# Fourteen to twenty-six seven-product slabs in the down projections of a two-block fp32 kernel, with VectorE's and ScalarE's steps around them reordered

## The edit

`SEVEN` goes from 14 slabs to 26: five in stages 0, 3, 5 and 9, four in stage 2, and two in stage 7, which had none. `PAIRED` lets some of them follow each other without a plain slab between. The token sums of a stage's fifth slab, and those of stage 7, lie in memory of `z_sb`. ScalarE makes the high part of a made slab in two halves, the first as soon as the first of three VectorE instructions of the block sums is done. VectorE makes the low part of the last tail slab ahead of the joins and not behind them.

```diff
-SEVEN = {0: (3, 5, 7), 2: (3, 5), 3: (3, 5, 7), 5: (3, 5, 7), 9: (3, 5, 7)}
+SEVEN = {0: (3, 4, 5, 6, 7), 2: (3, 4, 5, 6), 3: (3, 4, 5, 6, 7), 5: (3, 4, 5, 6, 7), 7: (3, 4), 9: (3, 4, 5, 6, 7)}
+PAIRED = (0, 1, 1, 2, 2)
...
+        def sums_place(n, i):
+            if behind_kv(n):
+                return z_raw[:, i], z_lo[:, i], z_hi[:, i]
+            if i < 4:
+                return s_raw[:, i], s_lo[:, i], s_hi[:, i]
+            return z_raw[:, i - 4], z_lo[:, i - 4], z_hi[:, i - 4]
...
         def down_order(n):
             plain = [d for d in range(FC // 2) if d not in sevens(n)]
             order = []
-            for d in sevens(n):
-                order += [plain.pop(0), d]
+            for i, d in enumerate(sevens(n)):
+                if len(order) - i <= PAIRED[i]:
+                    order.append(plain.pop(0))
+                order.append(d)
             return order + plain
...
                 if k in SUMS_OF:
-                    act.wait_ge(b_sums, SUMS_OF[k] + 1)
-                else:
-                    act.wait_ge(arrived[slot], 32 * loads_to(k))
+                    act.wait_ge(b_sums, 2 * SUMS_OF[k] + 1)
+                    nc.scalar.activation(w_hi[:, slot, 0:1024], raw[:, slot, 0:1024], ACT.Copy)
+                    act.wait_ge(b_sums, 2 * SUMS_OF[k] + 2)
+                    nc.scalar.activation(w_hi[:, slot, 1024:SLAB], raw[:, slot, 1024:SLAB], ACT.Copy).then_inc(high_ready, 1)
+                    return
+                act.wait_ge(arrived[slot], 32 * loads_to(k))
...
                     if sevens(n):
-                        split_to(first_slab[n + 1] - 2)
+                        split_to(first_slab[n + 1] - 1)
                         act.wait_ge(slab_used, last_seven(n))
...
-                step(nc.vector.tensor_tensor(made[:, 0:2, :], b[:, 0:3:2, :], b[:, 3:4, :].to_broadcast([P, 2, 512]), ALU.subtract))
+                nc.vector.tensor_tensor(made[:, 0:2, :], b[:, 0:3:2, :], b[:, 3:4, :].to_broadcast([P, 2, 512]), ALU.subtract).then_inc(b_sums, 1)
+                dve.wait_ge(b_sums, 2 * SUMS_OF[k + 1] + 1)
...
                         dve.wait_ge(h_ready, 2 * FT * f + 2 * j + 2)
+                        if behind_kv(n) or sevens(n).index(j) >= 4:
+                            dve.wait_ge(xT_ready, 4 * (inputs_before(n) + 1))
...
                     if sevens(n):
-                        split_to(first_slab[n + 1] - 2)
-                        dve.wait_ge(slab_used, last_seven(n))
+                        split_to(first_slab[n + 1] - 1)
                         shared_products(n, 0.5)
```

More of the change, by code:

```diff
@@ L81, in two_block_kernel @@
         x_sb = sb("x_sb", [P, NT, D])
+        z_raw, = layer_memory([("z_raw", [P, 2, 4, P], F32)])
+        z_lo, z_hi = layer_memory([("z_lo", [P, 2, 4, P], F32R), ("z_hi", [P, 2, 4, P], F32R)])
         z_sb = sb("z_sb", [P, NT, D])
@@ L119, in two_block_kernel @@
             ("tmp", [P, 512], F32), ("o_norm", [P, 2, S], F32)])
-        n_seven = max(map(len, SEVEN.values()))
-        _, s_raw = layer_memory([("s_raw_pad", [P, 96], F32), ("s_raw", [P, n_seven, 4, P], F32)])
-        _, s_lo, s_hi = layer_memory([("s_pad", [P, 96], F32), ("s_lo", [P, n_seven, 4, P], F32R), ("s_hi", [P, n_seven, 4, P], F32R)])
+        _, s_raw = layer_memory([("s_raw_pad", [P, 96], F32), ("s_raw", [P, 4, 4, P], F32)])
+        _, s_lo, s_hi = layer_memory([("s_pad", [P, 96], F32), ("s_lo", [P, 4, 4, P], F32R), ("s_hi", [P, 4, 4, P], F32R)])
         P1, P5, P6, P7 = bank[0], bank[5], bank[1], bank[4]
+        def sums_place(n, i):
[4 more added lines that the diff above has]
+            return z_raw[:, i - 4], z_lo[:, i - 4], z_hi[:, i - 4]
         ms_of = [o_norm[:, 0, :], gain[:, 2, 0:S]]
@@ L1156, in feature_tile @@
                             act.wait_ge(s_made, seven_before[n] + i + 1)
-                            nc.scalar.activation(s_hi[:, i], s_raw[:, i], ACT.Copy).then_inc(s_high, 1)
+                            s, _, hi = sums_place(n, i)
+                            nc.scalar.activation(hi, s, ACT.Copy).then_inc(s_high, 1)
                         act.wait_ge(slab_used, s0 + 2 * j + 2)
@@ L1227, in split @@
                 if k in BLOCKS_OF:
[L1228 removed]
+                    dve.wait_ge(b_sums, 2 * SUMS_OF[k + 1] + 2)
                 dve.wait_ge(high_ready, k + 1)
@@ L1289, in shared_products @@
                 step(onto(rest, p1.unsqueeze(1).to_broadcast([P, 2, 512])))
-                nc.vector.scalar_tensor_tensor(out=right, in0=P5[:].unsqueeze(1).to_broadcast([P, 2, 512]), scalar=-1.0 if has_ln(n) else -factor,
-                                               in1=right, op0=ALU.mult, op1=ALU.add)
+                step(nc.vector.scalar_tensor_tensor(out=right, in0=P5[:].unsqueeze(1).to_broadcast([P, 2, 512]),
+                                                    scalar=-1.0 if has_ln(n) else -factor, in1=right, op0=ALU.mult, op1=ALU.add))
             def layer_norm(n, tt, factor):
@@ L1890, in feature_tile @@
                             dve.wait_ge(s_high, seven_before[n] + i + 1)
-                            nc.vector.tensor_tensor(s_lo[:, i], s_raw[:, i], s_hi[:, i].bitcast(F32), ALU.subtract).then_inc(s_ready, 1)
+                            s, lo, hi = sums_place(n, i)
+                            nc.vector.tensor_tensor(lo, s, hi.bitcast(F32), ALU.subtract).then_inc(s_ready, 1)
                         split_to(s0 + 2 * j + 1 + LEAD)
                     def token_sums(j):
-                        s, a = s_raw[:, sevens(n).index(j)], [[h[:, c, tt * P:(tt + 1) * P] for c in range(2)] for tt in range(NT)]
+                        s, _, _ = sums_place(n, sevens(n).index(j))
+                        a = [[h[:, c, tt * P:(tt + 1) * P] for c in range(2)] for tt in range(NT)]
                         dve.wait_ge(h_ready, 2 * FT * f + 2 * j + 2)
+                        if behind_kv(n) or sevens(n).index(j) >= 4:
+                            dve.wait_ge(xT_ready, 4 * (inputs_before(n) + 1))
                         nc.vector.tensor_tensor(s[:, 2, :], a[0][0], a[1][0], ALU.subtract)
@@ L2305, in combined @@
                         def combined(m):
-                            return s_hi[:, i, m, :], s_lo[:, i, m, :]
+                            _, lo, hi = sums_place(n, i)
+                            return hi[:, m, :], lo[:, m, :]
                         own = [(P1, tokens(0, 0), 0), (Y[0][0], tokens(1, 0), 1), (Y[0][1], combined(3), 2)]
```

## The program it belongs to

```python
def first_block(x, ...):
    for l in range(1):
        x = layer_norm(alpha * x + 0.5 * swiglu(x, ...), ...)
        x = layer_norm(alpha * x + hybrid_mixer(x, ...), ...)
        x = layer_norm(alpha * x + 0.5 * swiglu(x, ...), ...)
    return x

def swiglu(x, w_gate, w_up, w_down):          # 1024 -> 2816 -> 1024
    return (jax.nn.silu(x @ w_gate) * (x @ w_up)) @ w_down

def second_block(x, ...):
    h = x
    for layer in range(2):
        h = h + 0.5 * _swiglu(_rmsnorm(h, ...), ...)
        hn = _rmsnorm(h, ...)
        h = h + (_short_conv(hn, ...) if layer < 1 else _nsa(hn, ..., *shared))
        h = h + 0.5 * _swiglu(_rmsnorm(h, ...), ...)
        if layer == 0:
            shared = _shared_kv(h, ...)
    return h
```

## Baseline

| What | Value |
|---|---|
| median of three runs | 1590.94 us |
| the profiled execution's own time, and its span | 1590.62 us, 1588.9 us |
| TensorE (PE) busy | 1581.3 us, 100% |
| VectorE (DVE) busy | 1138.0 us, 72% |
| ScalarE (ACT) busy | 831.8 us, 52% |
| DMA, all queues | 291.23 MB, mean 183 GB/s |
| chain that ended last | PE 95%, DVE 3%, ACT 1% |
| seven-product slabs | 14: three in stages 0, 3, 5, 9, two in stage 2 |

### One profiled run, no edit

The page is one execution under the profiler, slowest core; times in us unless marked ns, Lnnn a source line. Parts: engine busy times, 40 slices in busy tenths (PEclk is TensorE's granted clock), DMA queues, the critical chain, the costliest instruction groups (busy, mean ns, idle before and its releaser), DMA issues.

```text
span 1588.9 us, 21336 instructions
## 1 busy us (share of the span) xinstructions
PE 1581.3 (100%) x8746; PEld 1360.9 (86%) x8746; DVE 1138.0 (72%) x1384; ACT 831.8 (52%) x1125; POOL 35.5 (2%) x53
## 2 busy tenths in 40 slices
PE   9999999999999999999999999999999999999999
PEld 7888898878888888888899888889888888888887
DVE  6678856798767777768757677877766557766785
ACT  5555354775455535555444555556555436545552
POOL 0000000000000000000000000001000011000000
PEclk9999999999999999999999999999999999999999
DMA  9555684445566456655465655657565551056643
GB/s 308 187 197 187 198 270 151 137 139 180 164 206 226 171 199 196 192 183 213 158 225 176 196 185 172 236 176 250 175 188 199 187 199 58 25 167 193 193 154 117
DMA packets 228385, 291.23 MB, mean 183 GB/s; under 512 B 10628, under 2 KB 203840, under 8 KB 228160
## 3 DMA queue, kind: packets, MB, share of 16 engines
q1 hardware_dynamic: 228016, 289.61, 55.0%
q10 hardware_dynamic: 272, 0.26, 0.0%
HBM read 288.78 MB, written 1.05 MB: 182 GB/s over the span
## 4 chain that ended last, share of the span: by engine, by line
PE 95%; DVE 3%; ACT 1%; DMA 0%; POOL 0%; issue 0%; SPq 0%; DVEq 0%
PE bank L2204 24%; PE bank L2209 13%; PE bank L1990 7%; PE bank L1995 7%; PE bank L1999 7%; PE bank L2081 6%; PE bank L2073 6%; PE bank L2068 6%; PE bank L2042 2%; PE bank L2049 2%; PE bank L2044 2%; PE bank L2322 1%; PE bank L2319 1%; PE bank L2317 1%; PE bank L2640 1%; PE bank L1960 1%
## 5 line engine op out<-in xcount | busy, mean ns | idle before, releaser
L1230 DVE TENSOR_TENSOR w_lo<-raw,w_hi 128x2048 fp32r<-128x2048 f32 (+1 forms) x281 | 623.8, 2245 | 93.5 <-ACT w_hi L779 90.4
L779 ACT ACTIVATE w_hi<-raw 128x2048 fp32r<-128x2048 f32 (+1 forms) x280 | 524.8, 1884 | 155.4 <-DVE raw L1218 52.9
L2204 PE MATMUL bank<-xT,w_hi 128*128 128x512 f32 x1664 | 397.3, 391 | 0.0
L2204 PEld LDWEIGHTS bank<-xT,w_hi 128*128 128x128 f32 x1664 | 306.2, 188 | 59.5
L2209 PEld LDWEIGHTS bank<-xT,w_lo 128*128 128x128 f32 x1664 | 213.3, 191 | 8.1
L2209 PE MATMUL bank<-xT,w_lo 128*128 128x256 f32 x1664 | 215.9, 283 | 0.0
L1161 ACT ACTIVATE silu<-bank 128x256 f32<-128x256 f32 x104 | 34.3, 381 | 193.6 <-PE bank L2209 193.6
L2068 PE MATMUL bank<-w_hi,xT 128*128 128x512 f32 (+2 forms) x448 | 117.7, 392 | 0.0
L2081 PE MATMUL bank<-w_lo,xT 128*128 128x512 f32 (+2 forms) x456 | 115.3, 384 | 0.1
L2073 PE MATMUL bank<-w_hi,xT 128*128 128x512 f32 (+2 forms) x448 | 114.4, 384 | 0.0
L1995 PE MATMUL bank<-w_hi,hT_lo 128*128 128x512 f32 x416 | 107.3, 390 | 0.0
(11 more groups left out here) (325 smaller groups left out, 1820.7 us busy)
## 6 DMA issues: line engine op xcount, KB each, us to landing
raw<-in_ffn_w_gate_up_dram SPq DMA_DIRECT2D x176, 512.0 KB, 4.8
raw<-in_ffn_w_down_dram SPq DMA_DIRECT2D x132, 512.0 KB, 4.1
raw<-in_w_in_dram SPq DMA_DIRECT2D x44, 512.0 KB, 4.9
raw<-in_ffn_w_gate_dram SPq DMA_DIRECT2D x42, 512.0 KB, 4.1
raw<-in_ffn_w_up_dram SPq DMA_DIRECT2D x42, 512.0 KB, 5.1
raw<-in_conv_w_in_dram SPq DMA_DIRECT2D x24, 512.0 KB, 4.7
raw<-in_kv_w_dram SPq DMA_DIRECT2D x12, 512.0 KB, 4.8
raw<-in_w_out_dram SPq DMA_DIRECT2D x8, 512.0 KB, 3.7
```

Of the source, the lines that this page charges most:

```text
L779: nc.scalar.activation(w_hi[:, slot, 0:width], raw[:, slot, 0:width], ACT.Copy).then_inc(high_ready, 1)
L1230: nc.vector.tensor_tensor(w_lo[:, slot, 0:width], raw[:, slot, 0:width], w_hi[:, slot, 0:width].bitcast(F32), ALU.subtract).then_inc(low_r ...
L2204: nc.tensor.matmul(o[:], hi[:, c, at], x, start=kh == 0 and c == 0, stop=False, skip_group_check=True)
```

## Expected

TensorE was taken as the bound, busy 1581.3 of 1588.9 us. Saving -8.2, waits for VectorE +10.5 and clock +1.4 gave +3.7 on 1590.62, 1594.3; with 0.3 to the median, 1594.6 us, range 1588.5 to 1599.

## Timing with the edit

The edit hardly moved the run time (+0.34%).

The change takes 1596.24 us (median of five runs, 1594.63 to 1598.18) against 1590.94 us before: ratio 1.0034, 95% interval 1.0022 to 1.0045. It is slower, by 5.3 us; 1594.6 was forecast. The profiled execution's own time is 1597.07 us, its span 1595.3 us, 6.4 us more than before. A repeat of the same kernel gave 1596.22 us (1595.48 to 1601.11). Before, all runs lie within 1 us.

What follows compares the result with a forecast made beforehand.

Steps and rivals of the forecast that it cites:

- The saving of 8.2 us: TensorE's path: twelve plain slabs become seven-product slabs, each 0.68 us shorter, 8.2 us in all.
- The joins wait for nobody: VectorE at stage 3's tail: joins end at 765.2, tail begins at 761.81 and P1's copy with it; no wait.
- the token sums at nothing: Feature part: token sums of twelve more tiles fit into VectorE's wait with 0.3 us to spare, costed at nothing.
- Stages 7 and 9: Ends of these stages: VectorE has idle time enough for the added work, so no wait of TensorE.
- Stage 0, 5.0 us: Stage 0's end: VectorE's add begins at 186.3, due at 181.2, so TensorE stands still 5.0 us.
- Stages 3 and 5, 1.9 us each: Ends of stages 3 and 5: VectorE's add comes late, at 774.6 against 772.8 in stage 3; TensorE waits 1.9 us each.
- The walk: VectorE's queue summed without any wait, from the first block sums behind the last feature tile to the add; 6.66 us per seven.
- Stage 2, "586.2" for the add, 1.2 us: Stage 2's end: VectorE's add begins at 586.2, due at 585.0, so TensorE waits 1.2 us.
- The 0.5 us set aside for gaps: Allowance over four stages for gaps in VectorE's queue, raising the summed waits from 10.0 to 10.5 us.
- The low part moved ahead of the joins is the same 2.2 us in the same queue.: VectorE at the tail: moving the last slab's low part ahead of the joins leaves the work unchanged, costed at nothing.
- The halves, "they remove VectorE's wait of 0.19 us": ScalarE's two half instructions for a made slab's high part are free and remove VectorE's 0.19 us wait behind each block sum.
- The clock, 1.4 us once: TensorE's clock falls behind stage 0's pause only, costing 1.4 us; pauses of 1 to 2 us are too short.

Runs made afterwards that it cites:

- e1: The change with its new seven-product slabs in stages 7 and 9 alone, the other stages as before: 1588.38 us, ratio 0.9982 to before.
- e7: The change plus extra matmuls of no use on TensorE in the long pauses of stages 0 and 2: 1593.93 us, ratio 1.0019 to before.
- e6: The change with the low part of the tail's last slab behind the joins again: 1594.98 us, ratio 1.0026 to before.
- e5: The change with a made slab's high part as one instruction behind all its sums, not two halves: 1600.07 us, ratio 1.0061 to before.
- e9: The change once more, with no edit: 1596.22 us, ratio 1.0035 to before.
- e4: The change with one more next-stage low part ahead of the add in stages 3 and 5: 1604.36 us, ratio 1.0083 to before.
- e3: The change with next-stage low parts moved behind tile 0's norm (two in stage 0, one in stages 2, 3, 5): 1587.37 us, ratio 0.9978 to before.
- e8: The change, one seven fewer and last tail low part behind joins in stages 0, 2; one next-stage low part later in 3, 5: 1584.98 us, ratio 0.9964.

## Looking back

### Why the prediction was right

Its forecast, that VectorE becomes late at the ends of stages 0, 2, 3 and 5 and eats up more than the sevens save, is what happened.

- **The saving of 8.2 us.** Right: e1 has 2.7 us for four sevens.
- **"The joins wait for nobody", the token sums at nothing.** Right: the wait of VectorE in the feature part shrank from 1.01 us to 0.41 us (98.78 in stage 0, still released by ScalarE), so VectorE is not late there and TensorE does not wait. Stages 7 and 9: right by e1, though the add of stage 9 now waits 0.24 us (1584.03) where it had 7.87 us; VectorE was in time there by a hair.
- **Stage 0, 5.0 us.** 4.83 us of idle time, 5.1 with the 0.3 us for the second half of the input (seen at full clock in e7). VectorE's add was worked out for 186.3 and began at 186.23.
- **Stages 3 and 5, 1.9 us each.** The forecast counted up to the second half of the input, so its 1.9 us stand against 1.28 us of idle time and the 0.3 us of waiting inside the eight transposes, 1.6 in all. The walk took 6.66 us for a seven; the halves make it 6.58, and four of these are the 0.3 us that are left.
- **Stage 2, "586.2" for the add, 1.2 us.** The mis-sized term: 3.06 us, 3.4 with the same 0.3 us for the second half (an estimate here). The walk was made "without any wait", and a wait of 2.21 us for a load stood in it. Less that wait it comes out: 593.21 - 2.21 = 591.0, the walk's 586.2 shifted by the 4.8 us by which the stage itself began later. The 0.5 us set aside for gaps was too little for it. Such waits were there to see in the trace of before: in the same down part VectorE waits 0.78, 0.95 and 0.22 us for high parts, and 1.15 and 3.09 us (at 576.55 and 581.93) for those of the next stage's slabs; ScalarE waits for loads ahead of them. Only then there was still slack behind them.
- **"The low part moved ahead of the joins is the same 2.2 us in the same queue."** Wrong as an argument for a cost of nothing: e6 shows 1.0 us of TensorE's waiting on one side and the load's wait on the other. On balance the medians differ by 1.3 us in favour of the old order, which the two intervals leave open.
- **The halves, "they remove VectorE's wait of 0.19 us".** Right in kind; 0.28 us per seven by e5.
- **The clock, 1.4 us once.** The size was right (1.42 us in e7's comparison), but by luck: it was the loss of six matmuls at the program's start, and nothing ties that to the 3.41 us stretches here. The number was not right: two drops in the profiled execution, three in e9's. Pauses that the forecast held to be too short ("pauses of 1 to 2 us are not") were followed by a drop too (1.65 us in e5, 1.86 us in e9). The Trainium skill, page "TensorE: Matmul & The Clock Gate", Part 1, has an idle TensorE fall back to 1.2 GHz; these rows agree that it falls, 0.50 granted behind the pauses of 4.83 and 3.06 us.

On the profiled execution: -8.2 + 10.45 of idle time + 2 x 1.4 of half clock + 4 x 0.3 for the second half of the input = 6.3, against 6.4 measured. In stage 0 these 0.3 us show at full clock in e7: 10.10 us from tile 0's transposes to tile 1's against 9.79 before (188.04 to 197.83). The forecast had 3.7. Stage 2 brought 2.2 more, which is the wait for the late load, the second drop 1.4 and stage 0 0.1; stages 3 and 5 took 0.3 less each, and the 0.5 set aside was not needed elsewhere. The median of the five runs lies 0.8 us under this execution, so that it came closer to the forecast than the profile did.

### What to carry to other kernels

A busy share of 72% does not say that an engine has room: walk its queue from the last common point to the instruction that the bound engine waits for, with the waits for loads that stand in it, and compare that with the due time. Work added to an engine is paid one for one as soon as its slack before that one instruction is gone (e4), so look first for what can stand behind that instruction instead of ahead of it (e3, e8). Add such an optimisation stage by stage, as far as the slack of each reaches: ten sevens, with some low parts put elsewhere in the queue, gain 5.9 us (e8); twelve in all places lose 5.3.

### What the runs showed of the hardware

- The half clock does not follow from the length of a pause alone. Half grants came behind pauses of 1.65 us (e5, stage 2, where the clock fell 0.9 us after TensorE had resumed), 1.86, 2.85, 3.06 and 3.48 us; none came behind 3.12 us (e6, stage 0), 2.42 us (e5, stages 3 and 5) and 1.57 us (e4, stage 2). In stage 0 of e4 and e9 the clock fell within the pause (in e4 at 189.32, in a pause of 4.62 us that ended at 191.60) and stayed at half for 6.83 us. In stage 0 of e5 it fell within the pause too (at 192.02, 0.5 us before the end of 5.72 us). This and the other half stretches inside the program, those at its start and end apart, lasted 3.41 us. What decides when it falls is not shown.
- One part in 32 of a 1 MB load can land 1.2 to 1.3 us behind the other 31, and the whole slab waits for it: ScalarE began on that slab at 579.47, the last part having landed at 579.45.
- Of two VectorE instructions of the same form in a row, the second starts 0.09 us before the first has ended (2.20 us apart, 2.29 us each). Behind a wait that overlap is lost, so a wait costs more than its idle time shows.
